# A mixture-of-experts layer: one flag for seven experts instead of a branch for each

**Trace summary.** The page is one execution under the profiler, slowest core; times in us unless marked ns, Lnnn a source line. Parts: engine busy times, 40 slices in busy tenths (PEclk is TensorE's granted clock), DMA queues, the critical chain, the costliest instruction groups (busy, mean ns, idle before and its releaser), DMA issues.

```text
span 1949.3 us, 20714 instructions
## 1 busy us (share of the span) xinstructions
PE 1803.6 (93%) x8590; PEld 875.1 (45%) x8590; DVE 549.3 (28%) x1356; ACT 282.6 (14%) x651; POOL 32.4 (2%) x44
## 2 busy tenths in 40 slices
PE   5998899798999999999999977899799979997997
PEld 2454555444444454444556655343334333442442
DVE  3207456533322343210142854201010110101012
ACT  2211143212000001000122321001101010110010
POOL 0001000000000000000010000000000000000000
PEclk8999889699999999999999987999899989998999
DMA  9223242044666497462212016999999999999994
GB/s 354 77 76 118 73 149 82 1 145 145 222 200 208 152 319 241 160 213 80 87 33 76 1 43 245 374 341 371 389 391 372 375 392 389 362 390 393 381 378 185
DMA packets 227100, 437.63 MB, mean 225 GB/s; under 512 B 9640, under 2 KB 79656, under 8 KB 226856
## 3 DMA queue, kind: packets, MB, share of 16 engines
q1 hardware_dynamic: 226984, 435.99, 62.2%
HBM read 434.92 MB, written 1.05 MB: 224 GB/s over the span
## 4 chain that ended last, share of the span: by engine, by line
PE 86%; DVE 6%; issue 3%; DMA 2%; ACT 1%; POOL 0%; SPq 0%; POOLq 0%; DVEq 0%
PE bank L999 16%; PE bank L1098 16%; PE bank L528 11%; PE bank L1055 8%; PE bank L1111 8%; PE bank L1006 4%; PE bank L625 3%; PE bank L1062 2%; PE bank L643 2%; PE bank L1091 1%; PE bank L782 1%; DVE mem L1715 1%; PE bank L979 1%; PE bank L564 1%; DVE Y L1715 1%
## 5 line engine op out<-in xcount | busy, mean ns | idle before, releaser
L999 PE MATMUL bank<-mem,X 128*64 128x512 f32 (+1 forms) x1536 | 324.8, 571 | 45.5 <-issue 45.5
L1098 PE MATMUL bank<-mem 128*128 128x512 f32 (+1 forms) x768 | 312.3, 560 | 1.5 <-ACT mem L1411 1.5
L528 PE MATMUL bank<-mem 128*128 128x512 f32 (+1 forms) x544 | 222.4, 567 | 2.9 <-ACT mem L1411 2.9
L1411 ACT ACTIVATE mem<-bank 128x256 f32<-128x256 f32 (+3 forms) x260 | 114.4, 454 | 712.5 <-PE bank L1098 318.2
L999 PEld LDWEIGHTS bank<-mem,X 128*64 128x64 f32 x1536 | 107.6, 139 | 225.7 <-issue 218.2
L1098 PEld LDWEIGHTS bank<-mem 128*128 128x128 f32 x768 | 143.7, 191 | 145.2 <-issue 140.1
L1715 DVE TENSOR_TENSOR GATE<-GATE,bank 128x256 f32<-128x256 f32 (+1 forms) x72 | 23.8, 359 | 531.3 <-ACT GATE L1411 531.3
L1111 PE MATMUL bank<-mem 128*128 128x512 f32 x352 | 158.9, 592 | 0.0
L528 PEld LDWEIGHTS bank<-mem 128*128 128x128 f32 x544 | 105.2, 196 | 109.7 <-issue 103.7
L1055 PE MATMUL bank<-mem,GATE 128*64 128x512 f32 x640 | 144.5, 593 | 0.0
L1411 ACT ACTIVATE GATE<-bank 128x256 f32<-128x256 f32 (+2 forms) x120 | 41.2, 371 | 573.5 <-PE bank L999 412.4
(11 more groups left out here) (227 smaller groups left out, 1411.1 us busy)
## 6 DMA issues: line engine op xcount, KB each, us to landing
mem<-in_moe_w_gate SPq DMA_DIRECT2D x80, 1024.0 KB, 11.5
mem<-in_moe_w_up SPq DMA_DIRECT2D x80, 1024.0 KB, 13.8
mem<-in_moe_w_down SPq DMA_DIRECT2D x40, 2048.0 KB, 14.5
mem<-in_w_ada SPq DMA_DIRECT2D x24, 1024.0 KB, 5.3
mem<-in_w_ada SPq DMA_DIRECT2D x10, 2048.0 KB, 8.1
mem<-in_ffn_w_gate SPq DMA_DIRECT2D x20, 1024.0 KB, 5.5
mem<-in_ffn_w_up SPq DMA_DIRECT2D x20, 1024.0 KB, 8.1
mem<-in_ffn_w_down SPq DMA_DIRECT2D x20, 1024.0 KB, 10.0
```

Source lines behind the costliest of these rows:

```text
L528: last = mm(o, lhsT(k), rhs(k), start=(k == 0), stop=(k == KD - 1))
L999: last = mm(o[64 * h:64 * h + 64, 0:n], xe[:, k, 0:64], gu[:, k, :, n // 2 * h:n // 2 * h + n // 2], start=k == 0, stop=k == KD - 1)
L1098: last = mm(bank[4 + b][:, 0:2 * u], ht[:, k, (b0 + b) * P:(b0 + b) * P + P], gu[:, k, :, 0:u], k == 0, k == KD - 1)
L1411: return nc.scalar.activation(o, i, func, **kw)
```

**Starting point.**

- median of 3 runs: 1954.48 us (1954.3 to 1960.55)
- the profiled execution: 1951.11 us, span 1949.3 us
- mean granted TensorE clock: 0.949 of full
- PE busy over the span: 1803.6 us (93%)
- chain that ended last: PE 86%, DVE 6%, issue 3%, DMA 2%
- L999 PE MATMUL, 128x512: x1536, 571 ns mean, 45.5 us idle before, "issue"
- L1006 PE MATMUL, 128x256 (96-row experts only): x1408, 380 ns mean
- loads of in_moe_w_gate, in_moe_w_up: x80 each of 1024 KB, x16 each of 512 KB
- loads of in_moe_w_down: x40 of 2048 KB, x8 of 1024 KB
- expert 0, first matmul of the 96-row part L1006: 1229.6 us
- first matmul after an expert boundary: 1325.3 us, 1403.6 us, 1507.4 us

**Reference program.**

```python
def moe_swiglu(h, router, wg, wu, wd):
    t = h.reshape(-1, shp[-1])                       # 256 x 1024
    logits = (t @ router).astype(F32)
    top_v, top_i = lax.top_k(logits, MOE_TOP_K)      # 2 of 8
    top_w = jax.nn.softmax(top_v, axis=-1)
    combine = jnp.sum(jax.nn.one_hot(top_i, N_EXPERTS, dtype=F32) * top_w[..., None], axis=1).astype(h.dtype)
    out = jnp.zeros_like(t)
    for e in range(N_EXPERTS):
        out = out + combine[:, e:e + 1] * swiglu(t, wg[e], wu[e], wd[e])   # 1024 -> 2816 -> 1024
    return out.reshape(shp)
```

**Modification.** Expert 0 always runs the 96-row code, outside any branch. The other experts are ordered so that one of at most 64 tokens and a larger one alternate, beginning with the smaller, as far as both last. If at least four of experts 1 to 7 have at most 64 tokens and no expert has over 96, one flag leads into seven experts written one after another (64, 96, 64, 96, 64, 96, 64 rows). Otherwise a second flag leads to the old form with two branches for each expert, and to the second turns. TensorE reads the two flags in step 2 of expert 0; the table of second turns, which VectorE computed before expert 0, is computed in its steps 3, 4 and 5. ScalarE has the same form as TensorE (not repeated below).

```diff
+        def path_flags(eng):
+            at = 3 * NE + 2 * TURNS + 1
+            return [eng.value_load(table[0:1, at + w:at + w + 1], min_val=0, max_val=1) for w in range(2)]
+        def rows_in_line(p):
+            return 64 if p % 2 else ROWS
-        def experts(eng, job, at=None):
-            now = sizes(eng, 0)
-            which = [0] * NE
-            for e in range(NE):
+        def experts_by_size(eng, job, at=None, which=0):
+            now = sizes(eng, 1)
+            for e in range(1, NE):
...
@@ TensorE, expert_job
                     if s == 2:
                         turn_gather(j)
+                    if s == 2 and j == 0:
+                        pe.wait_ge(table_ready, 1)
+                        flags = path_flags(pe)
...
@@ TensorE
                     gather(0)
-                    pe.wait_ge(table_ready, 1)
-                    more = experts(pe, lambda e, rows, *_: expert_job(e, e > 0, e < NE - 1, rows))
-                    put_back(NE - 1)
-                    with pe.If(more):
...
+                    in_line, by_size = expert_job(0, False, True, ROWS)
+                    with pe.If(in_line):
+                        for e in range(1, NE):
+                            expert_job(e, True, e < NE - 1, rows_in_line(e))
+                        put_back(NE - 1)
+                    with pe.If(by_size):
+                        more = experts_by_size(pe, lambda e, rows, *_: expert_job(e, True, e < NE - 1, rows))
+                        put_back(NE - 1)
+                        with pe.If(more):
...
@@ VectorE, expert_job
                     if s == 2 and has_next:
                         build_gather(j + 1, after, 0.0)
+                    if j == 0 and s == 3:
+                        again_counts()
+                        again_turn(0)
+                    if j == 0 and s == 4:
+                        again_turn(1)
+                        again_turn(2)
+                    if j == 0 and s == 5:
+                        again_turn(3)
+                        again_turn(4)
+                        dve.sem_inc(again_ready, 1)
...
@@ VectorE
-                    link(tt(kind[:, 1, :], few, few[:, 0:1].broadcast_to([P, NE]), ALU.is_equal))
-                    link(v.tensor_scalar(kind[:, 0, :], kind[:, 1, :], -1.0, 1.0, ALU.mult, ALU.add))
+                    v.tensor_copy(kind[:, 0, :], few)
+                    link(v.tensor_copy(kind[:, 1, :], wide))
...
+                    link(v.tensor_reduce(pe_col[:, 0:1], few[:, 1:NE], AX_X, ALU.add))
+                    link(v.tensor_reduce(pe_col[:, 1:2], over[:, 0, :], AX_X, ALU.add))
+                    link(v.tensor_scalar(pe_col[:, 0:1], pe_col[:, 0:1], 3.5, None, ALU.is_gt))
+                    link(v.tensor_scalar(pe_col[:, 1:2], pe_col[:, 1:2], 0.5, None, ALU.is_lt))
+                    link(tt(pe_col[:, 0:1], pe_col[:, 0:1], pe_col[:, 1:2], ALU.mult))
+                    link(v.tensor_scalar(pe_col[:, 1:2], pe_col[:, 0:1], -1.0, 1.0, ALU.mult, ALU.add))
+                    link(v.tensor_copy(table[:, 3 * NE + 2 * TURNS + 1:3 * NE + 2 * TURNS + 3], pe_col))
                     dve.sem_inc(table_ready, 1)
...
+                    which = expert_at(dve, 1)
+                    in_line, by_size = path_flags(dve)
+                    expert_job(0, 0, False, True, ROWS, after=which)
+                    with dve.If(in_line):
+                        for p in range(1, NE):
+                            after = expert_at(dve, p + 1) if p + 1 < NE else None
+                            expert_job(p, which, True, p < NE - 1, rows_in_line(p), after=after)
+                            which = after
+                        add_last(NE - 1, 0)
+                        dve.sem_inc(layer_done, 1)
```

More of the change, by code:

```diff
@@ L285, in fcon @@
             return fpos if name == "pos" else fdecay[:, FILT[name][0]:FILT[name][1]]
-        table = ctx.enter_context(nc.sbuf_tensor("table", [P, 3 * NE + 2 * TURNS + 1], mybir.dt.int32))
+        table = ctx.enter_context(nc.sbuf_tensor("table", [P, 3 * NE + 2 * TURNS + 3], mybir.dt.int32))
         def con(name):
@@ L411, in turn_expert @@
             return eng.value_load(table[0:1, 3 * NE + 2 * i + 1:3 * NE + 2 * i + 2], min_val=0, max_val=NE - 1)
-        def experts(eng, job, at=None):
-            now = sizes(eng, 0)
-            which = [0] * NE
-            for e in range(NE):
+        def path_flags(eng):
[6 more added lines that the diff above has]
+            for e in range(1, NE):
                 then = sizes(eng, e + 1) if e + 1 < NE else None
-                if at is not None and e + 1 < NE:
-                    which[e + 1] = at(eng, e + 1)
+                after = at(eng, e + 1) if at is not None and e + 1 < NE else 0
                 if e == NE - 1:
@@ L424, in experts @@
                 with eng.If(now[0]):
-                    job(e, 64, *which[e:e + 2])
+                    job(e, 64, which, after)
                 with eng.If(now[1]):
-                    job(e, ROWS, *which[e:e + 2])
-                now = then
+                    job(e, ROWS, which, after)
+                now, which = then, after
             return again
@@ L1064, in down @@
                     last.then_inc(down_used, 1)
+                flags = None
                 pe.wait_ge(xe_ready, j * 2 + 2)
@@ L1081, in expert_job @@
                 down(MSTEPS - 1)
+                return flags
             def put_back(j, ago=0):
@@ L1189, in _ @@
                     gather(0)
-                    pe.wait_ge(table_ready, 1)
-                    more = experts(pe, lambda e, rows, *_: expert_job(e, e > 0, e < NE - 1, rows))
-                    put_back(NE - 1)
-                    with pe.If(more):
[L1194 to L1199, removed]
+                    in_line, by_size = expert_job(0, False, True, ROWS)
[7 more added lines that the diff above has]
+                        with pe.If(more):
+                            again = second_turns(pe)
+                            for i in range(TURNS):
+                                with pe.If(again[i]):
+                                    gather(NE + i)
+                                    expert_job(NE + i, False, False, P)
+                                    put_back(NE + i)
         @block.sync
@@ L1691, in _ @@
                     act.wait_ge(table_ready, 1)
[L1692 to L1698, removed]
+                    in_line, by_size = path_flags(act)
+                    expert_job(0, True, ROWS)
+                    with act.If(in_line):
+                        for e in range(1, NE):
+                            expert_job(e, e < NE - 1, rows_in_line(e))
+                    with act.If(by_size):
+                        more = experts_by_size(act, lambda e, rows, *_: expert_job(e, e < NE - 1, rows))
+                        with act.If(more):
+                            again = second_turns(act)
+                            for i in range(TURNS):
+                                with act.If(again[i]):
+                                    take_gathered(NE + i)
+                                    expert_job(NE + i, False, P)
         @block.vector
@@ L2263, in build_gather, with again_counts, again_turn @@
                 last.then_inc(g_ready, 1)
+            def again_counts():
+                link(v.memset(before[:, 0, 0:1], 0.0))
+                for w in range(2):
+                    if w:
+                        link(tt(before[:, 1, 0:1], before[:, 0, NE - 1:NE], over[:, 0, NE - 1:NE], ALU.add))
+                    for e in range(1, NE):
+                        link(tt(before[:, w, e:e + 1], before[:, w, e - 1:e], over[:, w, e - 1:e], ALU.add))
+            def again_turn(t):
+                turns = table[:, 3 * NE:3 * NE + 2 * TURNS].rearrange("p (t w) -> p t w", w=2)
+                for w in range(2):
+                    link(v.tensor_scalar(hot[:, w, 0, :], before[:, w, :], float(t), None, ALU.is_equal))
+                link(tt(hot[:, :, 0, :], hot[:, :, 0, :], over, ALU.mult))
+                link(tt(few, hot[:, 0, 0, :], hot[:, 1, 0, :], ALU.add))
+                link(tt(wide, few, con("iota")[:, 0:NE], ALU.mult))
+                link(v.tensor_reduce(shifts[:, t:t + 1], hot[:, 1, 0, :], AX_X, ALU.add))
+                link(v.tensor_scalar(shifts[:, t:t + 1], shifts[:, t:t + 1], -float(P), -float(ROWS),
+                                     ALU.mult, ALU.add))
+                link(v.tensor_reduce(pe_col[:, 0:1], few, AX_X, ALU.add))
+                link(v.tensor_reduce(pe_col[:, 1:2], wide, AX_X, ALU.add))
+                ins = v.tensor_copy(turns[:, t, :], pe_col)
+                link(ins)
+                if t == 0:
+                    link(v.tensor_copy(table[:, 3 * NE + 2 * TURNS:3 * NE + 2 * TURNS + 1], pe_col[:, 0:1]))
             def expert_job(j, e, has_last, has_next, rows, turn=0, after=None):
@@ L2478, in _ @@
                         link(v.tensor_copy(table[:, NE * w:NE * w + NE], place))
```

(19 more changed lines are left out.)

**Outcome.** Change in run time: -1.6%.

| | before | after |
|---|---|---|
| median | 1957.51 us (4 runs, 1954.3 to 1963.63) | 1927.28 us (4 runs, 1920.43 to 1931.19) |
| profiled span | 1949.3 us | 1918.5 us |
| expert stage: from the first gather matmul to the end of the span | 741.6 us (from 1207.7) | 709.8 us (from 1208.7) |

The change makes the kernel 1.6% faster: ratio 0.9837, 95% interval 0.9813 to 0.9861. No edit of this document touches the part ahead of the expert stage, but that part ends between 1207.5 and 1220.1 us in the seven traces of this document.

What follows compares the result with a forecast made beforehand. It took the weight transfers to bind: TensorE gains 42.7 us, but the transfers give back only about 18 us of dips, plus 2.5 at the end, so 20 us less, 1934 us, between 1923 and 1945.

Steps and rivals of the forecast that it cites:

- Expert 0's products will start near 1215: Start of the expert stage: expert 0's products start on the gathered tokens, removing 9.4 us of TensorE "issue" after the table's release.
- Three gaps of 11.1 us at the boundaries go: Boundaries from a 64-row to a 96-row expert: TensorE no longer loses 11.1 us at each of three.
- The transfers bind: Expert stage before the change: loading 276.8 MB of weights sets the time; a pair takes 182.0 us, its transfers 178 us.
- They can give back their dips, about 18 us: Weight transfers in the expert stage: about 8 us regained by 1300, some 4 us in each later pair, about 18 in all.
- 2.5 us at the end: End of the kernel: most of the 3.0 us between VectorE's last sum and the store goes, a gain of 2.5 us.
- The table of second turns costs nothing in expert 0: Three steps of expert 0: four to five us more of VectorE in each, beside 16 us of matmuls, at no cost.

**Why the prediction was right or wrong.**

The prediction said 1934 us, 20 us faster, between 1923 and 1945. The kernel took 1927.28 us, 30 us less than the one before. Direction and range held. One step, on what bounds the kernel before, was wrong, and the size came out too small; that the time still lies in the range owes something to the range's width.

**The main cause.** An expert with few tokens runs a block of code for 64 rows, a larger one a block for 96 rows, and the kernel before has both blocks, each behind a test, for every expert. TensorE lost time each time it passed over blocks that were not taken: 9.4 us ahead of expert 0 (with the reading of flags), and 11.1 to 11.5 us at each of three boundaries from a 64-row to a 96-row expert. When only the order of the two blocks in the program was exchanged, with the same loads and sizes, the long gaps moved to the other boundaries (10.6 to 13.2 us each), and the expert stage got 17.3 us longer. With all eight experts in a straight line, but expert 0 still waiting for its flags, the kernel took 1931.22 us (ratio 0.9842); with the early start of expert 0 alone, 1943.99 us (0.9925). The gain ended where the transfers of weights began to hold TensorE up, from 340 us into the stage on.

The traces add up. Gone are 44.8 us of idleness (the 45.5 us less 0.7 us in which TensorE still waits for ScalarE at the start), 6.8 us by which the 16 matmuls behind each of the four long gaps had been slower, and 2.9 us at the end, together 54.5 us. What came back are 16.8 us of waits for weights and 5.2 us of slower matmuls behind them, together 22.0 us. The difference is 32.5 us; the expert stage became 31.8 us shorter. Where the second weight matrix of experts 1 to 7 is loaded to a quarter only, in both kernels, no wait for a transfer is left and the same sum gives 40.7 + 6.8 + 2.8 = 50.3 us; the expert stages lie 50.3 us apart.

**"Expert 0's products will start near 1215": right.** They started at 1216.1 instead of 1224.6. Most of the 9.4 us was the pass over one block, about 6.3 us, and at most 3.1 us the reading of four flags, as the kernel with the blocks exchanged shows: there the same flags are read and no block is passed over ahead of expert 0.

**"Three gaps of 11.1 us at the boundaries go": right.** None is left. Each also had a price behind it that the sum left out: 16 matmuls that take 3.6 us at the full clock took 5.0 to 6.0 us after a gap (granted clock 0.77 in the window 1390 to 1420 of the kernel before).

**"The transfers bind": wrong for the kernel before, right for the one after from its second pair on.** This is the step that failed. With a quarter of the bytes of experts 1 to 7 left out (three quarters of their second weight matrix), the kernel before took 0.9999 of its time (0.9979 to 1.002), and already with all bytes TensorE had no wait for a transfer in its trace. A pair of one 96-row and one 64-row expert took 182.0 us there, which the prediction held against 178 us of transfers; the trace shows it as 170 us of TensorE's work and 11.6 us of gaps. The loads were issued late because TensorE had not freed their slots, 344.5 us of waiting in all. Here a transfer rate of 378 GB/s went with transfers that did not bind; the waits told.

**"They can give back their dips, about 18 us": the term that was too small.** The prediction let no pair be faster than its transfers, and so gave each later pair some 4 us. But the three slots, each with the weights of one step, held a lead of loaded weights, and while it lasted TensorE ran at its own pace: the first pair took 167.8 us in place of 182.0, a gain of 14.2 us. TensorE first waited for a load at 1548, 332 us after expert 0's first product; the next two pairs gained 1.4 and 2.8 us and took 180.2 and 177.8 us. The stretch up to the first pair gained 11.5 us where the prediction had about 8. Without the end, the expert stage became 28.9 us shorter (31.8 - 2.9). That there is a cap, and that it lies near 178 us for a pair, was right.

How much the cap cost is shown by the same cut of bytes in the kernel after: it became 22.5 us faster (1904.75 against 1927.28), and the two kernels with the cut lie 49.6 us apart. So the transfers took about 19 us off the gain (50.3 - 31.8 by the expert stage).

**"2.5 us at the end": right.** The store now follows VectorE's last sum by 0.08 us instead of 2.97.

**"The table of second turns costs nothing in expert 0": right.** TensorE's waits for VectorE over the stage are the same as before, 2.9, 2.0 and 0.8 us.

What a gap consists of stays open in part. The Trainium skill, page "Runtime: NRT & Kernel Launch", section "Instruction fetch mechanics", says that a taken branch whose target lies outside the pages at hand makes the sequencer fetch it by DMA before it can go on, and that straight code is fetched ahead. The traces of the kernel before agree with it as far as they go: in each of the three gaps over two blocks, three packets of 16 KB fell on one of the queues for instructions, and only two in the 67 us of the 64-row expert ahead of it. In the 9.4 us ahead of expert 0, where one block is passed over, it was one. The queue in the gap at 1392.5 and in the one at 1215.2 (packets, MB, share of 16 engines):

```profile
q8 instruction: 3, 0.05, 1.8%
q8 instruction: 1, 0.02, 0.7%
```

The view does not say for which engine a packet was. That the time of a gap is this fetch was not isolated by a run; shown is only that it belongs to the pass over blocks. The gaps were a little shorter (41.4 against 45.5 us) where the transfers were cut.

**What to carry to other kernels.**

Where an engine is close to the limit, look at what idles it at block boundaries. In this kernel "issue" in front of one side of a branch and not of the other was the price of code passed over, up to 13.2 us a time, and it was paid on the path. Put the code that is usually taken directly behind its test, and put several decisions behind one flag. Before saying that transfers bind, look for a wait of the engine on a transfer and of the queue on a slot; if the queue waits for slots, a faster engine will be followed up to the point where the slots' lead is used up. Price that lead in a forecast.

**What was not expected of the hardware.**

- Passing over two blocks cost TensorE 11.1 to 11.5 us, over one about 6.3 us, while ScalarE, which passed the same two tests over shorter blocks, began its next operation 0.88 to 1.18 us after the last one at the three boundaries of the kernel before. Entering a block directly behind the test cost TensorE about 0.5 us in the kernel before, with the flags read ahead.
- Reading flags into TensorE's registers with nothing else to do took 1.8 us for two (all experts in the line) and 3.1 us for four (blocks exchanged), each with the entry into the block behind it.
- In the kernel with the blocks exchanged, TensorE stopped a second time for 3.77 us after the first matmul behind a gap.
